# The last MLP slice of a hybrid decoder block: rows 2 and 3 finished ahead of rows 0 and 1

## The edit

The last two products of the last slice change places, so that rows 2 and 3 are completed by the last product but one and rows 0 and 1 by the last; their PSUM banks go by place and stay the same. The final norm and the stores go in the order 2, 3, 0, 1. GpSimd does its two joins before all four multiplications by the gain, where it did two of these first. On VectorE, rows 2, 3 and 0 are now finished with one fused instruction each (`finish_row`), and row 1 with a separate gain and scaling; before, this was rows 0 and 1 fused, and rows 2 and 3 separate. ScalarE scales the early halves of all four rows, where VectorE did row 2.

```diff
+    LAST_ROWS = (2, 3, 0, 1)
+    def place(t):
+        return LAST_ROWS.index(t)
+    def row_done(t):
+        return PLUS * LAST_FF + 7 + place(t)
...
     def turn_of(c, j):
-        return 7 - j if c == LAST_FF and j in (3, 4) else j
+        return (0, 1, 2, 4, 3, 6, 5)[j] if c == LAST_FF else j
...
         if c == LAST_FF and j >= 5:
-            return 2 * (j - 5) + t
+            return 2 * (6 - j) + t
...
     # sync engine
-        for t in range(TOK):
-            if t == 2:
-                sp.wait_ge(row2_ready, 1)
-            else:
-                sp.wait_ge(out_ready, min(t, 2) + 1)
-            sp.wait_ge(out_ready_hi, t + 1)
+        for t in LAST_ROWS:
+            sp.wait_ge(out_ready, place(t) + 1)
+            sp.wait_ge(out_ready_hi, place(t) + 1)
             sp.dma_start(out[0, P * t:P * t + P, :], x2[:, t, :]).then_inc(out_stored, 16)
...
     # GpSimd
         for t in range(2):
-            gain_first(t)
-        for t in range(2):
             pool.wait_ge(p7_joined, t + 1)
             pool.wait_ge(plus_done, PLUS * (LAST_FF - 1) + 9 + t)
             nc.gpsimd.tensor_tensor(x2[:, 2 + t, 0:512], x2[:, 2 + t, 0:512], whole[:, t, :],
                                     ALU.add).then_inc(c21_joined, 1)
-        for t in range(2, TOK):
+        for t in range(TOK):
             gain_first(t)
...
     # ScalarE
-        last_stats(0)
-        last_stats(1)
-        scale_out(0)
-        scale_out(1)
         last_stats(2)
         last_stats(3)
+        scale_out(2)
         scale_out(3)
+        for t in range(2):
+            last_stats(t)
+            scale_out(t)
...
     # VectorE
         for t in range(2):
-            plus_p3(LAST_FF, t)
+            plus_p4(LAST_FF, t)
         dve.wait_ge(gfin_in, 16)
-        for t in range(2):
-            finish_row(t)
-        plus_p4(LAST_FF, 0)
-        gain_rows(dve, TT, 2, rows_gained)
-        plus_p4(LAST_FF, 1)
-        row_rstd(2)
-        gain_rows(dve, TT, 3, last_gained)
-        dve.wait_ge(rows_gained, 1)
-        TS(x2[:, 2, half_cols(2, 1)], xg[:, 2, :], rstd[:, 2, 2:3], None, ALU.mult).then_inc(out_ready_hi, 1)
-        dve.wait_ge(gained, 3)
-        TS(x2[:, 2, half_cols(2, 0)], x2[:, 2, half_cols(2, 0)], rstd[:, 2, 2:3], None, ALU.mult).then_inc(row2_ready, 1)
-        row_rstd(3)
+        finish_row(2)
+        finish_row(3)
+        last_p3(0)
+        finish_row(0)
+        last_p3(1)
+        gain_rows(dve, TT, 1, last_gained)
+        row_rstd(1)
         dve.wait_ge(last_gained, 1)
-        TS(x2[:, 3, half_cols(3, 1)], xg[:, 3, :], rstd[:, 2, 3:4], None, ALU.mult).then_inc(out_ready_hi, 1)
+        TS(x2[:, 1, half_cols(1, 1)], xg[:, 1, :], rstd[:, 2, 1:2], None, ALU.mult).then_inc(out_ready_hi, 1)
...
     # TensorE
                 elif j == 5:
-                    pe.wait_ge(p1_joined, t + 1)
-                    pe.wait_ge(whole_set, t + 1)
+                    pe.wait_ge(p6_joined, t + 1)
...
                 elif j == 6:
-                    pe.wait_ge(p6_joined, t + 1)
+                    pe.wait_ge(p1_joined, t + 1)
+                    pe.wait_ge(whole_set, t + 1)
```

More of the change, by code:

```diff
@@ L252, in build @@
     f_sq = sem("f_sq"); f_lo_done = sem("f_lo_done"); out_ready = sem("out_ready"); gained = sem("gained")
-    rows_gained = sem("rows_gained"); last_gained = sem("last_gained"); row2_ready = sem("row2_ready"); out_ready_hi = sem("out_ready_hi")
+    last_gained = sem("last_gained"); out_ready_hi = sem("out_ready_hi")
     block = ctx.enter_context(nc.Block())
@@ L543, in gain_rows @@
     def gain_rows(eng, mult, t, done):
-        eng.wait_ge(plus_done, PLUS * LAST_FF + 7 + t)
+        eng.wait_ge(plus_done, row_done(t))
         mult(xg[:, t, :], x2[:, t, half_cols(t, 1)], gfin[:, half_cols(t, 1)], ALU.mult).then_inc(done, 1)
@@ L916, in scale_out @@
         def scale_out(t):
-            act.wait_ge(x_rstd, TOK + t + 1)
+            act.wait_ge(x_rstd, TOK + place(t) + 1)
             act.wait_ge(gained, t + 1)
@@ L923, in last_stats @@
         def last_stats(t):
-            act.wait_ge(plus_done, PLUS * LAST_FF + 7 + t)
-            row_stats(2, 1, last_half(t), t, 3 * TOK + t)
-            act.wait_ge(x_sq, 3 * TOK + t + 2)
+            act.wait_ge(plus_done, row_done(t))
+            row_stats(2, 1, last_half(t), t, 3 * TOK + place(t))
+            act.wait_ge(x_sq, 3 * TOK + place(t) + 2)
             act.wait_ge(x_rt, TOK + 2)
@@ L1500, in last_p5, with last_p3 @@
                 plus(LAST_FF, 3, t, 2 * side + t, 1, 0)
+        def last_p3(t):
+            plus(LAST_FF, 5, t, t, 1, PLUS * LAST_FF + 5 + t)
         def plus_p3(c, t):
-            plus(c, 5, t, t, 1, PLUS * c + (5 + t if c == LAST_FF else 3 + 2 * t))
+            plus(c, 5, t, t, 1, PLUS * c + 3 + 2 * t)
         def plus_p4(c, t):
@@ L1538, in row_rstd @@
         def row_rstd(t):
-            dve.wait_ge(x_rt, TOK + 2 + t + 1)
+            dve.wait_ge(x_rt, TOK + 2 + place(t) + 1)
             nc.vector.reciprocal(rstd[:, 2, t:t + 1], ms[:, 2, 1, t:t + 1]).then_inc(x_rstd, 1)
-            dve.wait_ge(x_rstd, TOK + t + 1)
+            dve.wait_ge(x_rstd, TOK + place(t) + 1)
         def finish_row(t):
```

## What the kernel has to compute

```python
def rmsnorm(x, g):
    y = x * lax.rsqrt(jnp.mean(x * x, axis=-1, keepdims=True) + EPS)
    return y * g
...
    x = x + mixed @ w_out[layer]
    h = rmsnorm(x, g_mlp[layer])
    x = x + jnp.square(jax.nn.relu(h @ w1[layer])) @ w2[layer]   # D_FF = 4096, D_MODEL = 1024
return rmsnorm(x, g_final)                                       # 512 tokens
```

## Where the time went without the edit

| what | value |
|---|---|
| time, median of 3 runs | 762.51 us (762.43 to 762.63) |
| profiled execution: its time, its span | 762.46 us, 760.6 us |
| PE busy | 744.7 us, 98% of the span |
| granted TensorE clock, share of full speed | 0.999 |
| start of the last matmul, its length | 752.97 us, 0.39 us |
| stores of `out`, median from issue to landing | 4 of 512 KB, 2.9 us |

### One profiled run, no edit

The page is one execution under the profiler, slowest core; times in us unless marked ns, Lnnn a source line. Parts: engine busy times, 40 slices in busy tenths (PEclk is TensorE's granted clock), DMA queues, the critical chain, the costliest instruction groups (busy, mean ns, idle before and its releaser), DMA issues.

```text
span 760.6 us, 10038 instructions
## 1 busy us (share of the span) xinstructions
PE 744.7 (98%) x3754; PEld 609.2 (80%) x3754; DVE 498.1 (65%) x937; ACT 359.5 (47%) x630; POOL 54.0 (7%) x51
## 2 busy tenths in 40 slices
PE   5999999999999999999999999999999999999996
PEld 4878888777777777888888888888888888888884
DVE  4679999665556673436752667656676567646687
ACT  7524631265556663732421755434443345334454
POOL 3210000000000100000000110011000200020014
PEclk9999999999999999999999999999999999999999
DMA  7673339932223430236238563688177935796322
GB/s 249 197 163 119 100 109 165 202 104 72 70 69 119 159 111 2 84 110 249 84 111 236 124 167 83 166 244 198 56 166 234 229 91 110 196 247 145 83 50 111
DMA packets 99505, 106.19 MB, mean 140 GB/s; under 512 B 10540, under 2 KB 68576, under 8 KB 98432
## 3 DMA queue, kind: packets, MB, share of 16 engines
q1 hardware_dynamic: 93120, 87.05, 40.0%
q0 software_dynamic: 5504, 16.78, 12.1%
q10 hardware_dynamic: 832, 1.71, 1.1%
HBM read 89.70 MB, written 5.34 MB: 125 GB/s over the span
## 4 chain that ended last, share of the span: by engine, by line
PE 93%; DVE 3%; ACT 1%; issue 1%; DMA 1%; POOL 0%; SPq 0%; DVEq 0%; ACTq 0%
PE ps L1642 28%; PE ps L1644 28%; PE ps L1643 27%; PE ps L1932 3%; PE ps L1913 2%; PE ps L1922 1%; DMA mixA<-in_x 1%; PE ps L1717 1%; DVE w_lo L1435 1%; PE ps L1846 1%; ACT w_hi L636 1%; PE ps L1829 1%; DVE x L1484 1%; PE ps L1806 0%; PE ps L1850 0%
## 5 line engine op out<-in xcount | busy, mean ns | idle before, releaser
L1642 PE MATMUL ps<-hT_hi,w_hi 128*128 128x512 f32 x384 | 152.5, 397 | 0.3 <-DVE hT_lo L1004 0.3
L1644 PE MATMUL ps<-hT_hi,w_lo 128*128 128x512 f32 x384 | 149.9, 390 | 0.0
L1643 PE MATMUL ps<-hT_lo,w_hi 128*128 128x512 f32 x384 | 149.5, 389 | 0.0
L1642 PE MATMUL ps<-w_hi,hT_hi 128*128 128x512 f32 x288 | 113.9, 395 | 1.1 <-POOL w_lo L561 1.1
L1644 PE MATMUL ps<-w_hi,hT_lo 128*128 128x512 f32 x288 | 112.3, 390 | 0.0
L1643 PE MATMUL ps<-w_lo,hT_hi 128*128 128x512 f32 x288 | 112.1, 389 | 0.0
L1435 DVE TENSOR_TENSOR w_lo<-raw,w_hi 128x1024 fp32r<-128x1024 f32 x78 | 95.6, 1235 | 22.8 <-ACT w_hi L872 21.5
L872 ACT ACTIVATE w_hi<-raw 128x1024 fp32r<-128x1024 f32 x78 | 81.7, 1052 | 56.2 <-PE ps L1644 56.2
L636 ACT ACTIVATE w_hi<-raw 128x1024 fp32r<-128x1024 f32 x62 | 64.7, 1057 | 57.7 <-PE ps L1644 54.5
L1032 DVE TENSOR_TENSOR w_lo<-raw,w_hi 128x1024 fp32r<-128x1024 f32 x58 | 70.1, 1222 | 31.2 <-ACT w_hi L636 30.6
L1642 PE MATMUL ps<-w_hi,fa_hi 128*128 128x512 f32 x224 | 87.1, 389 | 0.0
(11 more groups left out here) (258 smaller groups left out, 988.5 us busy)
## 6 DMA issues: line engine op xcount, KB each, us to landing
raw<-in_w SPq DMA_DIRECT2D x64, 512.0 KB, 4.9
raw<-in_w_in SPq DMA_DIRECT2D x44, 512.0 KB, 4.9
raw<-raw POOLq DMA_DIRECT2D x8, 1024.0 KB, 6.9
raw<-in_w_glu SPq DMA_DIRECT2D x8, 512.0 KB, 3.8
raw<-in_w_out SPq DMA_DIRECT2D x8, 512.0 KB, 3.7
T_w<-in_w SPq DMA_DIRECT2D x8, 512.0 KB, 6.7
T_w<-in_w POOLq DMA_DIRECT2D x8, 512.0 KB, 7.7
raw<-in_w POOLq DMA_DIRECT2D x8, 512.0 KB, 6.6
```

The source lines that it names most:

```text
L1642: nc.tensor.matmul(dst, a_hi, b_hi, start=start, stop=False)
L1643: nc.tensor.matmul(dst, a_hi, b_lo, start=False, stop=False)
L1644: return nc.tensor.matmul(dst, a_lo, b_hi, start=False, stop=stop)
```

## Measured

About level: a run takes 0.20% more time than it did.

The changed kernel takes 763.94 us (median of 13 runs), the kernel before 762.43 us (median of 13) beside it: a ratio of 1.0020, 95% interval 1.0012 to 1.0027, so about 1.5 us more (0.9 to 2.1). Of 33 further runs of the kernel before, 26 took 761.47 to 762.66 us and seven 763.31 to 763.90, and no trace shows what parts the two groups.

A forecast was written before the change was run, and what follows sets the result against it. TensorE was taken to bound the last slice, so only the tail, decided by VectorE's in-order queue, could move: 762.5 + 1.1 (tail order) + 0.3 (contention) - 0.3 (last store), about 763.6 us, between 762.2 and 764.6.

The forecast's parts named there:

- The order of the tail: VectorE's queue at the end: second addition behind row 0's finishing, 1.5 us later; last scaling 1.1 us later.
- Contention with GpSimd: GpSimd's work, ending about 1.7 us later, slows the fused scalings of rows 2 and 3: up to 0.5 us, 0.3 summed.
- The last store alone: At the end: the last store runs alone, its predecessor having started some 2.7 us earlier; 0.3 us back.
- TensorE not moved: Last slice: TensorE runs without a gap to 753.36 us; exchanging the products neither adds nor removes a matmul.
- The way to a time that is not slower: VectorE reaches the first addition near 750.6, row 0 is finished in TensorE's shadow; kernel about 761.7 us.

## Looking back

### Why the prediction came out right, and what it mis-sized

The change made the kernel 1.5 us slower, 763.94 against 762.43 us. The main cause is GpSimd's new order: its joins of `whole` to rows 2 and 3, moved ahead of the gains, now run beside both of VectorE's subtractions of `whole` (from the right halves of these rows). The subtractions take longer, and everything that VectorE does afterwards is later by as much. With that order alone, in the kernel before, the time was 763.55 us where the kernel before took 762.10 beside it: 1.4 us more (0.7 to 2.1), about as much as the whole change. With that order alone undone in the changed kernel it was 762.62 us, by the ratio of all runs 0.2 us above the kernel before (0.4 below to 0.9 above). In the trace the two subtractions take 3.17 us together instead of 2.39, and the first of the last two additions moves by the same 0.78 us, from 0.70 ahead of TensorE's end to 0.08 behind it.

The prediction of 763.6 us rested on four terms. That it came within 0.4 us of the measured time is in part luck: 0.3 us stood for scalings that lost nothing, while the subtractions, which it gave nothing, lost 0.78; of the 0.48 us that were missing, the order of the tail (0.14 us cheaper than forecast) and the last store (0.19 us) made up most.

- **The order of the tail, 1.1 us: the mechanism held in the trace, but less of the loss shows in the times.** It was said that the second addition, behind the finishing of row 0, would come 1.5 us later, and that the way from there to the last scaling would shrink from 1.7 to 1.3 us. In the trace the gap between the additions grows by 1.34 us and that way takes 1.32 us (from 757.73 to 759.05): a net 0.96 us. With the second addition put ahead again, the last scaling ended 1.44 us sooner, but 0.67 us went back to the last two stores, which then ran together; the time was 763.11 us, still 1.1 us above the kernel before (0.2 to 2.0). With GpSimd's order of before, the kernel took 762.62 us with row 1's addition behind row 0's finishing and 762.56 us with it ahead: there the order has no cost that the times show.
- **Contention with GpSimd, up to 0.5 us in the fused scalings, 0.3 in the sum: this is the step that failed.** It was right that a VectorE instruction with two SBUF operands is slow beside GpSimd, and wrong on which one would be. GpSimd's joins and gains were forecast to take 4.1 and 7.4 us and to reach over the fused scalings of rows 2 and 3. But the joins, moved ahead, took 2.99 us; GpSimd ended at 752.08 us, and the first fused scaling began at 752.85, so each scaling took its usual 0.75 us. The cost came at GpSimd's new beginning: its first join starts at 741.57 us, 0.38 us ahead of VectorE's first subtraction, which then takes 1.46 us where it took 0.69 before. The term, given 0.3 us, measured 0.78. That it is this overlap was shown by holding the joins back until the subtractions were done, in the kernel before with the joins ahead: the subtractions fell to 0.69 us each, and the median from 763.55 to 762.92 us (by the ratio 0.5 us above the kernel before, from 0.4 below to 1.4 above). The tail gained 0.58 us and not all that the subtractions gave back, since GpSimd's gains then ran beside the fused scalings, which grew from 0.75 us to 1.04 and 1.59.
- **The last store alone, 0.3 us back: 0.49 us measured**, from 3.52 to 3.03 us between the last scaling and the end.
- **TensorE not moved: right as to the change.** In the two profiles its end lies 0.95 us apart, but that difference has built up before the last slice: 0.35 us stand in the first weight matmul (14.24 and 14.59 us) and all of it by 281 us (280.79 and 281.74 for the same matmul), where both programs do the same; from there on it stays as it is. The profiled execution of the changed kernel took 764.66 us, 0.72 above its median.

So the tail grew by 0.78 + 0.96 - 0.49 = 1.25 us, and the spans differ by 1.25 + 0.95 = 2.2 us; the medians differ by 1.5 us, within whose interval (0.9 to 2.1) 1.25 lies. In this sum the order with its freed store nets 0.96 - 0.49 = 0.47 us, and the contention 0.78 is the larger part. The way to a time that is not slower, VectorE at the first addition by 750.6 us, did not come about: it was there at 754.39, and by estimate at 753.6 without the 0.78 us. For GpSimd's order alone the two traces show 0.87 us of growth behind TensorE's end and the medians 1.4 (0.7 to 2.1); the interval holds both, and where the rest of the 1.4 might lie was not found. The early part of the program is one place: by 281 us the seven traces lie from 0.54 us ahead of the kernel before to 0.95 behind it.

The Trainium skill's page "SBUF — State Buffer", section "Who interferes with whom", says that a VectorE instruction with two SBUF inputs contends with a GpSimd instruction that reads SBUF. The same page of the Trainium skill, section "SBUF: two separate sides", says that whichever of the two starts first has the ports that they share for its whole length, while the other waits. These traces agree: the subtraction takes 0.68 to 0.69 us, or 1.46 to 1.79 beside GpSimd, and VectorE's additions that read one operand from PSUM stay at 0.68 us beside GpSimd. What stays open is how often each engine wins in the kernel before: with GpSimd's order as before, two traces show one subtraction of the two held, and a third shows none and a longer GpSimd instruction in its place, and a profile tells of one execution only.

### What to carry to other kernels

When an off-path engine's work is moved ahead, look first at what stands beside its new beginning: each instruction of VectorE there with two SBUF operands, if it is on the path, can be held (here a subtraction took up to 1.79 us where it takes 0.69 alone), and all that follows in VectorE's queue is late by that much. Moving the overlap is not removing it: held back behind the subtractions, GpSimd met the fused scalings instead. And a chain of two last rows is best read addition to addition: putting one row's finishing between them cost 1.34 us in the trace, of which the shorter way from the second addition to the last scaling paid back 0.38 and the freed last store 0.49.

### What the runs showed of the hardware

The same program order can fall either way. In two kernels with GpSimd's order of before, its gain of row 1 and VectorE's first subtraction began at nearly the same moment (timelines of the changed kernel with GpSimd's order put back, then of the same with row 1's addition also put ahead; x2 is both subtractions together):

```profile
741.26 1.29 DVE L1544 TENSOR_TENSOR x<-x,whole 128x512 f32<-128x512 f32 x2
741.27 2.44 POOL L599 TENSOR_TENSOR x<-x,gfin 128x512 f32<-128x512 f32 x1
```
```profile
741.39 2.39 DVE L1545 TENSOR_TENSOR x<-x,whole 128x512 f32<-128x512 f32 x2
741.40 1.83 POOL L599 TENSOR_TENSOR x<-x,gfin 128x512 f32<-128x512 f32 x1
```

In the first both subtractions took 0.68 us and the gain 2.44; in the second the second subtraction took 1.79 us and the gain 1.83. One engine's wait was the other's pass, and which it was could not be told from the order of the instructions.
